# Value and denominator matmuls fused: blocks of ones inside the V layout of an encoder layer

## The chip, the cores and the metric

The kernel runs on the 8 cores of one Trainium2 chip. Each core works on one of the 8 sequences of the batch with the same program and shares nothing with the others. The metric is the device time of the slowest core, in microseconds (us).

## What is computed

A hybrid encoder layer: an input projection, two attention branches with 8 query heads and 2 key/value heads each, output gates, a merge and a LayerNorm. Cut to what matters here:

```python
# branch A: windowed (|t-s| <= 128), with a sink logit per head
s = einsum(q, k) * dh**-0.5 - slopes * dist          # masked outside the window
p = exp(s - m); denom = sum(p) + exp(sink - m)
ya = ((p / denom) @ v) * silu(za)
# branch B: over all 2048 positions, q and k normalised and rotated
yb = (softmax(einsum(q, k) * dh**-0.5) @ v) * silu(zb)
y  = (sigmoid(ga + b) * (ya @ w_proj_a) + sigmoid(gb + b) * (yb @ w_proj_b)) @ w_out
out = layer_norm(alpha * x + y)
```

Both attentions are computed without a running maximum: a numerator, exp(s) times V, a denominator, exp(s) times ones, and their quotient.

## The kernel before

The program is written as one list of operations in program order. A small recorder (`Sched`) finds who reads and writes what and puts semaphore waits between the engines; it reorders nothing, so each engine works through its operations in the order of the code. PE does the matmuls, ACT the exponentials, DVE and POOL the elementwise work, SP issues DMAs.

**Tensors.** Features stand on partitions. Query heads are paired: heads c and c+4 (c = 0 to 3) share the 128 partitions, the first in the lower half, the second in the upper half. `V` holds, for each of 16 key tiles of 128 positions, 256 columns: 64 for each of the two A heads and 64 for each of the two B heads. `ONES` is a separate 128 x 64 block. PSUM has eight banks; 0 to 3 hold scores in two sets of two, 4 to 7 the sums: for group `it` the numerators of both heads in bank 4 + it%2, the denominators in 6 + it%2. `SZ` holds the silu gates and takes the gated results.

**Stage A** (229 to 344 us) runs over c and over 16 key tiles j. A step is the scores of the next tile (two matmuls, one for each half), `a_exp` (exp on ACT, then the multiply with the position bias on DVE, into one of 4 slots of `PTA`), and `a_pv` two tiles back: up to 3 matmuls for each head with V, then as many with `ONES`, 64 output columns each, the lower head into the lower half of a bank and the upper one into the upper half. Every fourth tile ends a group, and the epilogue follows at once in program order: Ln with the sink as bias and Exp of -1 on ACT, which makes the reciprocal, then two multiplies on DVE, by the reciprocal and by `SZ`. `E2` holds its intermediates.

**Stage B** (344 to 634 us) runs over c, 4 chunks Q of 512 queries, and 16 key tiles. A step is the scores of the next tile, one exp over both heads (1024 columns) into one of two slots of `PTB`, two matmuls with V and two with `ONES`. After 16 tiles the epilogue does a DVE reciprocal and two multiplies. Nothing else is on DVE in B.

**Stage C** (634 to 802 us) computes gates and projections; a chunk is 24 matmuls of 512 columns into banks 0 to 3 or 4 to 7 in turn, then two Sigmoids and two multiplies. Its temporaries lie where the epilogue's do, so `switch`, a small memset on DVE, holds them until the last epilogue is done. A last stage applies `w_out` and the LayerNorm.

In the timeline every matmul has line 249, every activation line 258 and every tensor_tensor line 261, since helpers record them; they are told apart by operands: `PS<-QR` are scores, `PS<-TT,QR` are products with V, `PS<-TT,ONES` the denominators.

Of the kernel before, what the change touches and what calls it, by code (L numbers as in the profile page):

```python
# [8 lines left out]
F32 = mybir.dt.float32  # L9
BF16 = mybir.dt.bfloat16  # L10
# [163 lines left out]
def build_program(dbg=None):  # L174
# [19 lines left out]
    with contextlib.ExitStack() as es:  # L194
        def sb(name, shape, dt):
            return es.enter_context(nc.sbuf_tensor(name, shape, dt))

        XT = sb("XT", [128, 8, SEQ], BF16)
        SZ = sb("SZ", [128, 8, SEQ], BF16)
        QR = sb("QR", [128, 24576], BF16)  # L200
        WROT = sb("WROT", [128, 2, 8, 512], BF16)
# [43 lines left out]
        def tsl(n, w=512):  # L245
            return slice(n * w, (n + 1) * w)
# [54 lines left out]
        s.op("pool", lambda e: e.memset(ONES[:], 1.0), writes=[("ONES",)])  # L301
        act(ESINK[:], CV[:, 16:20], AF.Exp, reads=[("CV",)], writes=[("ESINK",)])

# [8 lines left out]
        def evac_rms(bank, n, gcol, dst, dst_key):  # L312
            inst = pipe_rr[0] % 2
            pipe_rr[0] += 1
            tsq, tu, tb = TSQ[:, inst, :], T1[3 * inst + 1], T1[3 * inst + 2]
            ksq, ku, kb_ = ("TSQ", inst), ("T1", 3 * inst + 1), ("T1", 3 * inst + 2)
            bm, br = 4 + inst, 6 + inst
# [66 lines left out]
        for pos in range(5):  # L384
            g = WSEQ[pos]
            slot = pos % 2
            if pos >= 1:
                load_w(WSEQ[pos + 1], (pos + 1) % 2)
            for n in range(4):
                for f in range(4):  # L390
                    kd = group_kinds[g][f]
                    if kd is None:
                        continue
                    inproj_chunk(slot, f, n, kd[0], kd[1])
            if g == 1:
                flush_rms(0)
                for t in range(16):
                    bank = next_bank()
                    for kc in range(8):
                        mm(PS[:, bank, 0:256], XT[:, kc, tsl(t, 128)], WROT[:, slot, kc, 256:512],  # L400
                           kc == 0, kc == 7, reads=[("W", slot, kc // 4), ("XT", t // 4, kc // 4)], writes=[("PS", bank)])
                    s.op("dve", (lambda t, bank: lambda e: e.tensor_copy(out=V[:, t, :], in_=PS[:, bank, 0:256]))(t, bank),
                         reads=[("PS", bank), RG_QR], writes=[("V", t)])

# [62 lines left out]
        def a_pv(c, n):  # L467
            it = c * 4 + n // 4
            ob, db = 4 + it % 2, 6 + it % 2
            js = [j for j in (n - 1, n, n + 1) if 0 <= j < 16]  # L470
            for lhs_kind, bank in (("v", ob), ("ones", db)):
                for h2 in range(2):
                    orow = slice(h2 * 64, h2 * 64 + 64)
                    for idx, j in enumerate(js):
                        qs_j = max(j - 1, 0) * 128
                        col = n * 128 - qs_j
                        lhs = V[:, j, h2 * 64:(h2 + 1) * 64] if lhs_kind == "v" else ONES[:, 0:64]
                        mm(PS[orow, bank, tsl(n % 4, 128)], lhs, PTA[:, j % 4, h2, col:col + 128],
                           idx == 0, idx == len(js) - 1,
                           reads=[("V", j), ("ONES",), ("PTA", j % 4), RG_QR, RG_TT], writes=[("PS", bank)])  # L480
# [26 lines left out]
        def b_rest(c, Q, j, sbk):  # L507
            slot = bstep[0] % 2
            bstep[0] += 1
            act(PTB[:, slot, :, :], PS[:, sbk:sbk + 2, :], AF.Exp, reads=[("PS", sbk), ("PS", sbk + 1), RG_TT],  # L510
                writes=[("PTB", slot)], scale=0.125)
            it = c * 4 + Q
            ob, db = 4 + it % 2, 6 + it % 2
            for h2 in range(2):
                orow = slice(h2 * 64, h2 * 64 + 64)
                mm(PS[orow, ob, :], V[:, j, 128 + h2 * 64:128 + (h2 + 1) * 64], PTB[:, slot, h2, :], j == 0, j == 15,
                   reads=[("V", j), ("PTB", slot), RG_QR, RG_TT], writes=[("PS", ob)])
            for h2 in range(2):
                orow = slice(h2 * 64, h2 * 64 + 64)
                mm(PS[orow, db, :], ONES[:, 0:64], PTB[:, slot, h2, :], j == 0, j == 15,  # L520
                   reads=[("ONES",), ("PTB", slot), RG_TT], writes=[("PS", db)])
# [207 lines left out]
```

How the kernel before makes its waits and increments, by code:

```python
        def run_stream(e, engobj):  # L118
            waited = {}
            def wait(semkey, sem, val):
                if waited.get(semkey, 0) >= val:
                    return
                waited[semkey] = val
                engobj.wait_ge(sem, val)
            for o in streams[e]:
                for d in o.deps:
                    p = ops[d]
                    if p.dma:
                        wait(("d",) + p.dsem, dsems[p.dsem[0]][p.dsem[1]], p.dval)
                    elif self._need_sync(p, o):
                        wait(("e", p.eng), esem[p.eng], p.cnt)
                if o.dma:
                    sem = dsems[o.dsem[0]][o.dsem[1]]
                    if o.dval > 16:
                        wait(("d",) + o.dsem, sem, o.dval - 16)
                    o.fn(engobj).then_inc(sem, 16)
                else:
                    ins = o.fn(engobj)
                    if o.signal:
                        ins.then_inc(esem[e], 1)
            if e in DMA_POOL:
                last = {}
                for o in streams[e]:
                    if o.dma:
                        last[o.dsem] = o.dval
                for k, v in last.items():
                    wait(("d",) + k, dsems[k[0]][k[1]], v)
```

## Time and profile before

| | |
|---|---|
| time, median of 3 runs | 898.68 us (898.53 to 898.84) |
| profiled execution | 898.35 us, span of its slowest core 896.8 us |
| spans of the eight cores | 893.4 to 896.8 us |
| busy: PE, ACT, DVE, POOL | 726.4, 450.5, 312.4, 172.6 us |
| matmul instructions | 4208, of which 880 with V and 880 with `ONES` |

The profile is one execution, read on its slowest core. A row of the timeline merges equal neighbours: start, time from the first start to the last end, engine, line, operation, tiles, array shape for matmuls (rows x columns), operand shape, count, and in brackets the engine's idle time before it and what ended that. Matmuls are pipelined and their ends are modelled, so the distance between starts tells their pace. PEld is the weight load.

### The profile page before, as it was taken

Reading aid. Unit: us, or ns where it says so; the run is one execution under the profiler, and the core shown is the slowest. Engines: PE = TensorE matmul, PEld = TensorE weight load, DVE = VectorE, ACT = ScalarE, POOL = GpSimd, SP = SyncE. Lnnn points to the kernel's source line nnn. Section 1 sums busy time; section 2 is a strip of 40 time slices with the busy share of each in tenths; the row PEclk is TensorE's granted clock in tenths of the full one; section 3 lists DMA queues with packets and bytes.
Section 4 is the critical chain, followed back from the end, with each engine's and each line's share of the span. In section 5 each row is a group of like instructions: output and inputs, shape, how many; then the busy total and the mean of one; then the engine's idle time right before and its main releaser. Section 6 shows DMA issues by size and latency. Waiting matters only on the chain.

```text
span 896.8 us, 12863 instructions; the slowest of 8 cores (893.4 to 896.8 us)
## 1 busy us (share of the span) xinstructions
PE 726.4 (81%) x4208; PEld 295.9 (33%) x4208; DVE 312.4 (35%) x425; ACT 450.5 (50%) x562; POOL 172.6 (19%) x140
## 2 busy tenths in 40 slices
PE   0789999888667677888888888888999999999750
PEld 0234447332334442222222222222344444444320
DVE  0000345555454441232223222322322222227885
ACT  0223021333555667888889988889422222213332
POOL 4000033555300000000000000000122232225666
PEclk9989999999665757999999999999999999999995
DMA  9973330300590000000000000000003030014653
GB/s 195 157 112 48 47 48 2 47 1 0 68 168 1 2 1 1 1 1 1 1 1 1 1 1 1 1 1 1 1 1 48 1 48 1 1 43 169 210 194 135
DMA packets 21648, 39.50 MB, mean 44 GB/s; under 512 B 1232, under 2 KB 14672, under 8 KB 21328
## 3 DMA queue, kind: packets, MB, share of 16 engines
q0 software_dynamic: 16112, 18.61, 14.9%
q1 hardware_dynamic: 5472, 20.07, 6.8%
q8 instruction: 35, 0.57, 0.3%
q14 instruction: 29, 0.24, 0.1%
HBM read 48.91 MB, written 8.39 MB: 64 GB/s over the span
## 4 chain that ended last, share of the span: by engine, by line
PE 55%; ACT 22%; DVE 9%; issue 7%; DMA 5%; POOL 2%; ACTq 1%; DVEq 0%; POOLq 0%
PE PS L249 55%; ACT TT L258 18%; DMA XT<-xT 5%; DVE TT L261 2%; ACT CW L258 2%; DVE STT L604 2%; DVE CW L320 2%; DVE TT L598 2%; ACT TSQ L258 1%; DVE TUR L324 1%; ACT SM L258 1%; ACTq L125 1%; POOL TT L261 0%; POOL XT L275 0%; POOL WROT L281 0%
## 5 line engine op out<-in xcount | busy, mean ns | idle before, releaser
L258 ACT ACTIVATE TT<-PS 128x1024 bf16<-128x1024 f32 (+2 forms) x320 | 300.4, 973 | 64.8 <-PE PS L249 62.6
L249 PE MATMUL PS<-XT,WROT 128*128 128x512 bf16 x1088 | 248.9, 385 | 31.5 <-DMA XT<-xT 31.5
L249 PE MATMUL PS<-TT,QR 128*64 128x512 bf16 (+1 forms) x880 | 144.4, 350 | 71.0 <-ACT TT L258 47.9
L249 PEld LDWEIGHTS PS<-XT,WROT 128*128 128x128 bf16 x1088 | 107.1, 99 | 170.1 <-issue 49.6
L249 PE MATMUL PS<-QR 64*128 64x512 bf16 (+2 forms) x640 | 129.0, 402 | 16.5 <-ACT TT L258 16.4
L249 PE MATMUL PS<-TT,ONES 128*64 128x512 bf16 (+1 forms) x880 | 141.8, 345 | 0.0
L261 POOL TENSOR_TENSOR QR<-TT 128x512 bf16<-128x512 f32 x32 | 40.5, 1267 | 522.1 <-DVE TT L261 522.1
L436 DVE RECIPROCAL TT<-PS 128x512 f32<-128x512 f32 x16 | 53.7, 3357 | 216.2 <-PE PS L249 216.2
L261 DVE TENSOR_TENSOR TT<-PS,TT 128x512 f32<-128x512 f32 x96 | 66.2, 691 | 147.8 <-PE PS L249 115.2
L249 PEld LDWEIGHTS PS<-TT,QR 128*64 128x64 bf16 x880 | 60.6, 122 | 156.2 <-issue 156.2
L258 ACT ACTIVATE TT<-PS,CV 128x512 f32<-128x512 f32 x64 | 43.8, 688 | 114.4 <-PE PS L249 114.4
L249 PEld LDWEIGHTS PS<-QR 64*128 64x128 bf16 x640 | 31.2, 94 | 135.6 <-issue 135.5
L249 PE MATMUL PS<-CW,QR 128*128 128x512 bf16 x256 | 56.7, 379 | 11.3 <-DVE TT L598 11.3
L249 PEld LDWEIGHTS PS<-TT,ONES 128*64 128x64 bf16 x880 | 63.1, 130 | 0.0
L249 PE MATMUL PS<-SZ,CW 128*128 128x512 bf16 x256 | 60.5, 379 | 0.0
L353 DVE CAST QR<-PS 128x512 bf16<-128x512 f32 x16 | 11.1, 692 | 104.4 <-PE PS L249 104.4
L261 POOL TENSOR_TENSOR TT<-TT,LNG 128x1024 f32<-128x1024 f32 x16 | 37.6, 2350 | 34.1 <-ACT TT L258 34.0
L261 DVE TENSOR_TENSOR TT<-TT 128x768 bf16<-128x768 bf16 (+1 forms) x64 | 32.7, 538 | 27.3 <-ACT TT L258 27.2
L258 ACT ACTIVATE SZ<-PS 128x512 bf16<-128x512 f32 x32 | 19.1, 597 | 41.1 <-PE PS L249 41.0
L249 PEld LDWEIGHTS PS<-CW,QR 128*128 128x128 bf16 x256 | 24.5, 98 | 43.4 <-issue 15.0
L258 ACT ACTIVATE CW<-PS 128x512 f32<-128x512 f32 x20 | 11.9, 597 | 51.6 <-PE PS L249 40.9
L249 PEld LDWEIGHTS PS<-SZ,CW 128*128 128x128 bf16 x256 | 25.0, 98 | 30.2
(43 smaller groups left out, 409.4 us busy)
## 6 DMA issues: line engine op xcount, KB each, us to landing
WROT<-win POOLq DMA_DIRECT2D x18, 512.0 KB, 10.1
TT<-x SPq DMA_DIRECT2D x16, 512.0 KB, 3.8
out<-TT SPq DMA_DIRECT2D x16, 512.0 KB, 2.8
XT<-xT POOLq DMA_DIRECT2D x8, 512.0 KB, 34.9
CW<-wo POOLq DMA_DIRECT2D x1, 2048.0 KB, 29.6
CW<-cos SPq DMA_DIRECT2D x1, 1024.0 KB, 8.3
CW<-sin SPq DMA_DIRECT2D x1, 1024.0 KB, 12.0
CW<-wpa POOLq DMA_DIRECT2D x1, 1024.0 KB, 12.4
```

The source lines that it names most:

```text
L125: engobj.wait_ge(sem, val)
L249: s.op("pe", lambda e: e.matmul(out, lhsT=lhsT, rhs=rhs, start=start, stop=stop), reads=reads, writes=writes)
L258: s.op("act", lambda e: e.activation(out=out, in_=in_, func=func, **kw), reads=reads, writes=writes)
L261: s.op(eng, lambda e: e.tensor_tensor(out=out, in0=in0, in1=in1, op=op), reads=reads, writes=writes)
L320: s.op("dve", lambda e: e.tensor_scalar_mul(out=tu, in0=pb, scalar1=CV[:, gcol:gcol + 1]), reads=[("PS", bank), ("CV",), RG_CW, ksq], writ ...
L324: s.op("dve", lambda e: e.tensor_copy(out=tur, in_=tu), reads=[ku], writes=[kur])
L353: s.op("dve", lambda e: e.tensor_copy(out=dst, in_=pb), reads=[("PS", bank), RG_QR], writes=[("QA", c, n)])
L436: s.op("dve", lambda e: e.reciprocal(out=e0, in_=PS[:, db, :]), reads=[("PS", db), RG_TT], writes=[k0])
L598: s.op("dve", lambda e: e.scalar_tensor_tensor(out=r4v, in0=x4v, scalar=DN_ALPHA, in1=PS[:, yb0:yb0 + 2, :], op0=ALU.mult, op1=ALU.add), r ...
L604: s.op("dve", (lambda h: lambda e: e.bn_stats(out=STT[:, inst, 6 * h:6 * h + 6], in_=r4[:, tsl(h)]))(h), reads=[kr], writes=[("STT", inst, ...
```

## The change

`V` gets 448 columns for each key tile, seven blocks of 64: blocks 0 and 2 are V of the two A heads with ones in block 1 between them, blocks 4 and 6 are V of the two B heads with ones in block 5, and block 3 is not written. One full-width matmul then takes 128 neighbouring columns: V and ones for the lower head, ones and V for the upper head. So a head's sum and denominator come from one matmul, in one bank: `be` has the lower head's sum in its lower half and its denominator in the upper half, `bo` has the upper head's denominator in its lower half and its sum in the upper half.

A denominator thus stands on the other half of the partitions than its sum. The epilogue makes the two reciprocals on half the partitions each, sends each to the other half by an SP DMA of 64 x 512 floats, multiplies the two halves apart, and then by `SZ`. The sinks stand in swapped order too (`ESINK`, columns 4 to 7). Beside it `TSQ` and `MATSR` lose their own buffers, with the copy that filled the latter.

```diff
-            ob, db = 4 + it % 2, 6 + it % 2
+            be = 4 + 2 * (it % 2)
+            bo = be + 1
...
+            for h2, bank in ((0, be), (1, bo)):
+                for idx, j in enumerate(js):
...
+                    lhs = V[:, j, 0:128] if h2 == 0 else V[:, j, 64:192]
+                    mm(PS[:, bank, tsl(n % 4, 128)], lhs, PTA[:, j % 4, h2, col:col + 128],
...
+            mm(PS[:, be, :], V[:, j, 256:384], PTB[:, slot, 0, :], j == 0, j == 15,
...
+            mm(PS[:, bo, :], V[:, j, 320:448], PTB[:, slot, 1, :], j == 0, j == 15,
...
             if sink:
-                act(e0, PS[:, db, :], AF.Ln, reads=[("PS", db), ("ESINK",), RG_TT], writes=[k0],
-                    bias=ESINK[:, c:c + 1], scale=1.0)
-                act(e0, e0, AF.Exp, reads=[k0], writes=[k0], scale=-1.0)
+                act(rr[hi], PS[hi, be, :], AF.Ln, reads=[("PS", be), ("ESINKSW",), RG_TT], writes=[krr[1]],
+                    bias=ESINK[hi, 4 + c:5 + c], scale=1.0)
+                act(rr[hi], rr[hi], AF.Exp, reads=[krr[1]], writes=[krr[1]], scale=-1.0)
+                act(rr[lo], PS[lo, bo, :], AF.Ln, reads=[("PS", bo), ("ESINKSW",), RG_TT], writes=[krr[0]],
+                    bias=ESINK[lo, 4 + c:5 + c], scale=1.0)
+                act(rr[lo], rr[lo], AF.Exp, reads=[krr[0]], writes=[krr[0]], scale=-1.0)
...
+                s.op("dve", lambda e: e.reciprocal(out=rr[hi], in_=PS[hi, be, :]), reads=[("PS", be), RG_TT],
+                     writes=[krr[1]])
+                s.op("dve", lambda e: e.reciprocal(out=rr[lo], in_=PS[lo, bo, :]), reads=[("PS", bo), RG_TT],
+                     writes=[krr[0]])
+            s.op("sp", lambda e: e.dma_start(out=rs[lo], in_=rr[hi]), reads=[krr[1], RG_TT], writes=[krs[0]], dma=True)
+            s.op("sp", lambda e: e.dma_start(out=rs[hi], in_=rr[lo]), reads=[krr[0], RG_TT], writes=[krs[1]], dma=True)
+            tt("dve", rr[lo], PS[lo, be, :], rs[lo], ALU.mult, reads=[("PS", be), krs[0], RG_TT], writes=[krr[0]])
+            tt("dve", rr[hi], PS[hi, bo, :], rs[hi], ALU.mult, reads=[("PS", bo), krs[1], RG_TT], writes=[krr[1]])
```

On DVE in stage A, from its start over the first group's epilogue, before (`TT<-TT` are the bias multiplies, `TT<-PS,TT` the multiply by the reciprocal, `SZ<-TT,SZ` the gating; `ds_sp` are semaphores of SP's DMAs, `es_act` is ACT's):

```order
L268 MEMSET SCR 128x1 [waits ds_sp2,es_act,es_dve,es_pool]
L261 TENSOR_TENSOR TT<-TT 128x2x256 [waits ds_pool0,es_act]
L261 TENSOR_TENSOR TT<-TT 128x768 [waits es_act] x5
L261 TENSOR_TENSOR TT<-PS,TT 128x512 [waits es_pe,es_act]
L261 TENSOR_TENSOR SZ<-TT,SZ 128x512 [waits es_dve]
L261 TENSOR_TENSOR TT<-TT 128x768 [waits es_act] x4
```

The same place on DVE now:

```order
L266 MEMSET SCR 128x1 [waits ds_sp2,es_act,es_dve,es_pool]
L259 TENSOR_TENSOR TT<-TT 128x2x256 [waits ds_pool0,es_act]
L259 TENSOR_TENSOR TT<-TT 128x768 [waits es_act] x5
L259 TENSOR_TENSOR TT<-PS,TT 64x512 [waits es_pe,es_act,ds_sp6,ds_sp7]
L259 TENSOR_TENSOR TT<-PS,TT 64x512 [waits es_pe]
L259 TENSOR_TENSOR SZ<-TT,SZ 128x512 [waits es_dve]
L259 TENSOR_TENSOR TT<-TT 128x768 [waits es_act] x4
```

The first of the two half-height multiplies waits for both DMAs of the epilogue, and the next four bias multiplies stand behind it.

On ACT at the same place, before (`PS,ESINK` is the Ln with the sink, `TT<-TT` its Exp, `TT<-PS` the exps of the steps):

```order
L258 ACTIVATE TT<-PS 128x768 x5
L258 ACTIVATE TT<-PS,ESINK 128x512
L258 ACTIVATE TT<-TT 128x512
L258 ACTIVATE TT<-PS 128x768 x4
L258 ACTIVATE TT<-PS,ESINK 128x512
```

And ACT now:

```order
L256 ACTIVATE TT<-PS 128x768 x5
L256 ACTIVATE TT<-PS,ESINK 64x512
L256 ACTIVATE TT<-TT 64x512
L256 ACTIVATE TT<-PS,ESINK 64x512
L256 ACTIVATE TT<-TT 64x512
L256 ACTIVATE TT<-PS 128x768 x4
```

Four half-height activations stand where two full ones stood, ahead of the same four exps.

On DVE at the end of stage B, over the last epilogue into stage C (`SCR` is the switch, the rows behind it are stage C's first multiplies), before:

```order
L436 RECIPROCAL TT<-PS 128x512 [waits es_pe]
L261 TENSOR_TENSOR TT<-PS,TT 128x512 [waits es_dve]
L261 TENSOR_TENSOR SZ<-TT,SZ 128x512 [waits es_dve]
L268 MEMSET SCR 128x1 [waits es_act,es_dve]
L268 MEMSET SCR 128x1
L261 TENSOR_TENSOR TT<-PS,TT 128x512 [waits es_dve,es_pe,es_act]
```

And now:

```order
L441 RECIPROCAL TT<-PS 64x512 [waits es_pe]
L443 RECIPROCAL TT<-PS 64x512 [waits es_pe]
L259 TENSOR_TENSOR TT<-PS,TT 64x512 [waits es_dve,ds_sp8,ds_sp9]
L259 TENSOR_TENSOR TT<-PS,TT 64x512
L259 TENSOR_TENSOR SZ<-TT,SZ 128x512 [waits es_dve]
L266 MEMSET SCR 128x1 [waits es_act,es_dve]
L266 MEMSET SCR 128x1
L259 TENSOR_TENSOR TT<-PS,TT 128x512 [waits es_dve,es_pe,es_act]
```

Two reciprocals, a wait for two DMAs and three multiplies now stand ahead of the switch.

## Rows read from the trace of the kernel before

**Rows 1.** Stretches: from:to, length, busy (count) of each engine, PEclk, DMA, GB/s

```profile
229.00:344.00 115.00, 77.99 (x872) 46.26 (x868) 55.00 (x99) 69.82 (x100) 5.20 (x6) 0.62 0.32 47
344.00:634.00 290.00, 239.52 (x1530) 67.67 (x1528) 71.13 (x45) 250.79 (x254) 0.00 (x0) 0.99 0.00 1
634.00:802.00 168.00, 168.00 (x781) 76.19 (x780) 48.88 (x69) 45.09 (x65) 43.27 (x36) 1.00 0.09 13
272.60:280.00 7.40, 5.84 (x60) 3.40 (x58) 3.71 (x7) 4.62 (x7) 0.00 (x0) 0.50 0.01 2
```

**Rows 2.** Timeline of ACT in stage A, one group from Ln to Ln

```profile
272.67 0.69 ACT L258 ACTIVATE TT<-PS,ESINK 128x512 f32<-128x512 f32 x1 [0.45 <-PE PS L249]
273.45 0.63 ACT L258 ACTIVATE TT<-TT 128x512 f32<-128x512 f32 x1
273.98 1.49 ACT L258 ACTIVATE TT<-PS 128x768 bf16<-128x768 f32 x2
...
279.71 0.69 ACT L258 ACTIVATE TT<-PS,ESINK 128x512 f32<-128x512 f32 x1 [0.45 <-PE PS L249]
```

**Rows 3.** Timeline of DVE in the same group

```profile
274.18 0.69 DVE L261 TENSOR_TENSOR TT<-PS,TT 128x512 f32<-128x512 f32 x1 [1.30 <-ACT TT L258]
274.97 0.69 DVE L261 TENSOR_TENSOR SZ<-TT,SZ 128x512 bf16<-128x512 f32 x1
275.58 1.02 DVE L261 TENSOR_TENSOR TT<-TT 128x768 bf16<-128x768 bf16 x2
```

**Rows 4.** Timeline of PE in the same group

```profile
276.28 0.32 PE L249 MATMUL PS<-TT,QR 128*64 128x128 bf16 x2 [0.51 <-DVE TT L261]
...
277.06 0.50 PE L249 MATMUL PS<-QR 64*128 64x384 bf16 x2
...
278.29 0.50 PE L249 MATMUL PS<-QR 64*128 64x384 bf16 x2
```

**Rows 5.** Waits of PE: total us, times, longest us

```profile
PE PS L249 <- DVE TT L261: 18.6, 20, 2.7
```

**Rows 6.** The page: DMA share in 40 slices; DMA issues, KB, median us to landing

```profile
DMA  9973330300590000000000000000003030014653
...
out<-TT SPq DMA_DIRECT2D x16, 512.0 KB, 2.8
...
MATS<-mats SPq DMA_DIRECT2D x1, 128.0 KB, 3.7
CV<-cvec SPq DMA_DIRECT2D x1, 16.0 KB, 1.9
```

**Rows 7.** Timeline of stage B, one loop of two steps, PE and ACT

```profile
561.00 1.94 ACT L258 ACTIVATE TT<-PS 128x1024 bf16<-128x1024 f32 x2 [0.32 <-PE PS L249]
...
562.17 0.41 PE L249 MATMUL PS<-TT,QR 128*64 128x512 bf16 x2 [0.40 <-ACT TT L258]
...
562.38 0.41 PE L249 MATMUL PS<-TT,ONES 128*64 128x512 bf16 x2
...
562.72 0.39 PE L249 MATMUL PS<-QR 64*128 64x512 bf16 x2
...
563.26 1.94 ACT L258 ACTIVATE TT<-PS 128x1024 bf16<-128x1024 f32 x2 [0.32 <-PE PS L249]
```

**Rows 8.** Timeline of PE: V projection; last full-width matmuls before the first scores

```profile
145.80 6.39 PE L249 MATMUL PS<-WROT,XT 128*128 128x256 bf16 x57
...
227.38 1.52 PE L249 MATMUL PS<-TUR,MATSR 128*128 128x512 f32 x2 [0.36 <-DVE TUR L324]
228.83 0.40 PE L249 MATMUL PS<-QR 64*128 64x256 bf16 x2
```

**Rows 9.** Timeline of the seam from stage B to stage C

```profile
634.02 3.63 PE L249 MATMUL PS<-XT,WROT 128*128 128x512 bf16 x16
634.19 3.36 DVE L436 RECIPROCAL TT<-PS 128x512 f32<-128x512 f32 x1 [13.14 <-PE PS L249]
...
639.47 1.28 ACT L258 ACT_TABLE_LOAD   x1 [6.15 <-PE PS L249]
```

More of the change, by code:

```diff
@@ L300, in build_program @@
                  reads=[RG_TT], writes=[("BIAS", hf)], dma=True)
-        s.op("pool", lambda e: e.memset(ONES[:], 1.0), writes=[("ONES",)])
-        act(ESINK[:], CV[:, 16:20], AF.Exp, reads=[("CV",)], writes=[("ESINK",)])
+        s.op("pool", lambda e: e.memset(V7[:, :, 1, :], 1.0), reads=[RG_QR], writes=[("ONES", 0)])
+        s.op("pool", lambda e: e.memset(V7[:, :, 5, :], 1.0), reads=[RG_QR], writes=[("ONES", 1)])
+        act(ESINK[:, 0:4], CV[:, 16:20], AF.Exp, reads=[("CV",)], writes=[("ESINK",)])
+        act(ESINK[:, 4:8], CV[:, 22:26], AF.Exp, reads=[("CV",)], writes=[("ESINKSW",)])
         bank_rr = [0]
@@ L314, in evac_rms @@
             pipe_rr[0] += 1
[L315 to L316 removed]
+            tsq, tu, tb = T1[3 * inst], T1[3 * inst + 1], T1[3 * inst + 2]
+            ksq, ku, kb_ = ("T1", 3 * inst), ("T1", 3 * inst + 1), ("T1", 3 * inst + 2)
             bm, br = 4 + inst, 6 + inst
@@ L401, in build_program @@
                            kc == 0, kc == 7, reads=[("W", slot, kc // 4), ("XT", t // 4, kc // 4)], writes=[("PS", bank)])
-                    s.op("dve", (lambda t, bank: lambda e: e.tensor_copy(out=V[:, t, :], in_=PS[:, bank, 0:256]))(t, bank),
-                         reads=[("PS", bank), RG_QR], writes=[("V", t)])
+                    s.op("dve", (lambda t, bank: lambda e: e.tensor_copy(
+                        out=V7[:, t, 0:7:2, :], in_=PS[:, bank, 0:256].rearrange("p (b f) -> p b f", b=4)))(t, bank),
+                        reads=[("PS", bank), RG_QR], writes=[("V", t)])
         flush_rms(0)
@@ L468, in a_pv @@
             it = c * 4 + n // 4
-            ob, db = 4 + it % 2, 6 + it % 2
+            be = 4 + 2 * (it % 2)
+            bo = be + 1
             js = [j for j in (n - 1, n, n + 1) if 0 <= j < 16]
[L471 to L480, printed above, removed]
+            for h2, bank in ((0, be), (1, bo)):
+                for idx, j in enumerate(js):
+                    qs_j = max(j - 1, 0) * 128
+                    col = n * 128 - qs_j
+                    lhs = V[:, j, 0:128] if h2 == 0 else V[:, j, 64:192]
+                    mm(PS[:, bank, tsl(n % 4, 128)], lhs, PTA[:, j % 4, h2, col:col + 128],
+                       idx == 0, idx == len(js) - 1,
+                       reads=[("V", j), ("ONES", 0), ("PTA", j % 4), RG_QR, RG_TT], writes=[("PS", bank)])
             if n % 4 == 3:
-                epilogue(ob, db, 0, c, n // 4, True)
+                epilogue(be, bo, 0, c, n // 4, True)
         for c in range(4):
@@ L512, in b_rest @@
             it = c * 4 + Q
[L513 to L521, printed above, removed]
+            be = 4 + 2 * (it % 2)
+            bo = be + 1
+            mm(PS[:, be, :], V[:, j, 256:384], PTB[:, slot, 0, :], j == 0, j == 15,
+               reads=[("V", j), ("ONES", 1), ("PTB", slot), RG_QR, RG_TT], writes=[("PS", be)])
+            mm(PS[:, bo, :], V[:, j, 320:448], PTB[:, slot, 1, :], j == 0, j == 15,
+               reads=[("V", j), ("ONES", 1), ("PTB", slot), RG_QR, RG_TT], writes=[("PS", bo)])
             if j == 15:
-                epilogue(ob, db, 1, c, Q, False)
+                epilogue(be, bo, 1, c, Q, False)
         seq = [(c, Q, j) for c in range(4) for Q in range(4) for j in range(16)]
```

32 lines of the change are left out of this document (16 added, 16 removed).

## Prediction, made before the changed kernel ran

> **What bounds the kernel now.** Read the stretches first [rows 1]. In stage A (229 to 344 us, windowed attention) PE is busy 78 of 115 us at a mean granted clock of 0.62, a mix of its two levels 1.2 and 2.4 GHz, and no engine is full. In stage B (344 to 634 us, global attention) ACT is busy 251 of 290 us and PE 240 at clock 0.99. In stage C (634 to 802 us, gates and projections) PE is busy throughout. So each stage has its own limit, and the change touches A and B and the seam between B and C.
>
> In A look at one group of four steps, from one Ln of the epilogue to the next: 272.67 to 279.71, 7.04 us [rows 2]. The epilogue's Ln and Exp stand on ACT ahead of the next exp, and its two multiplies stand on DVE ahead of the bias multiplies of the steps to come [rows 3]. The bias multiply ends the last wait: at 276.28 PE has idled 0.51 us for DVE [rows 4], and from there to the next Ln PE works without a gap, 1.23 us a step (277.06 to 278.29). Over the run PE waited 20 times, 18.6 us, for DVE multiplies [rows 5]. Thus whatever delays the bias multiply delays the group.
>
> In B two steps make a loop of 2.26 us (561.00 to 563.26): exp, the two PV matmuls, the two ones matmuls, the scores matmuls two steps on, exp again [rows 7]. ACT starts two exps at 563.26 and idles 0.32 us before them for PE. From the PV pair's start to the scores' start are 0.55 us (562.17 to 562.72), and these stand in the loop.
>
> **The fused matmuls, B.** The name of the change suggests half the PE work, since 1760 narrow matmuls become 880 wide ones. The rows say otherwise: a pair of 64-column matmuls is one row of 0.41 us, and the next pair starts 0.21 us after it [rows 7], which is what one full-width 512-column matmul takes: sixteen of them, C's first, fill 3.63 us with a last one of 0.38, a pitch of 0.217 [rows 9]. Both members of a pair run beside each other on the two halves of the array. Two pairs and two fused matmuls thus both stream for 0.43 us. The Trainium skill states the same rule against this change (TensorEngine Tiling, Key Properties: tiles operate independently); had the pairs run one after the other, fusing would save 2 x 0.21 us in 256 steps, 109 us, and by the rule and the row it saves nothing of that.
>
> What can be won is the rest of the 0.55 us, the turn from wide rows to the 64-row scores. The ones pair's row ends at 562.79 and the scores start 0.07 before [rows 7]; a full-width matmul before scores does the same, 228.90 against 228.83 [rows 8]. So the turn costs the same after a fused matmul: 0.217 to the second, 0.38 to its end, less 0.07, is 0.53 against 0.55. I take 0.03 us (the ones pair's second member starts slightly late) for each of 128 loops: **-3.8 us**. Bounds: no turn at all gives 0.55 - 0.43 = 0.12, -15.4 us; an equal turn and no offset gives 0. Weight loads cost nothing: in the V projection 57 matmuls of 256 columns, each with its own 128-column load, take 6.39 us, 0.11 us each [rows 8], so such loads keep up with A's 128-column matmuls at the lower clock too.
>
> **The epilogue, A: the main term.** The denominators now land on the other half of the partitions, so each epilogue computes two half-height reciprocals, sends both through SP as DMAs, and multiplies two half-height pieces before the gating multiply. No row shows a 64-partition ACT or DVE operation. I price one like 128 partitions with the same 512 elements each, because each partition still has its 512 to go through; the other end, half the price, is a rival below. The order shows that the first multiply waits for both DMAs.
>
> Before, from Ln: to Exp 0.78, to the PSUM multiply 0.73, to the gating multiply 0.79, to the bias multiply 0.61, together 2.91 us (272.67 to 275.58) [rows 2, 3]. Now:
> - Ln to Exp 0.78, Exp to the second Ln 0.53 (as 273.45 to 273.98), second Ln to its Exp 0.78: 2.09.
> - the second Exp to SP's issue 0.73, as that Exp to the DVE start.
> - issue to landing, 128 KB in 2 KB pieces. Between 1.9 us (16 KB, 128 bytes a partition) and 2.8 (512 KB out of the same tile, 4 KB a partition) [rows 6]; 2 KB a partition lies halfway, **2.3**. A dearer bound is 3.7, 128 KB at the start.
> - 0.1 to DVE, 0.61 between two independent multiplies, 0.79 to the gating one, 0.61 to the bias one: 2.11.
>
> The sum is 7.23 us, 4.32 later. What is queued behind: the bias multiplies on DVE, behind them PV on PE; ACT's next exp starts 1.31 later too, which the longer DVE wait covers. A group takes 11.4 us, and in it PE has 4.9 us of work, ACT 5.9, DVE 4.5, so nothing else comes last. What PE can do during the wait (scores, one PV, scores) it did there before too, so none of the 4.32 is hidden. There are 16 groups; the last one has only B behind it, which doesn't use DVE in its steps: 15 x 4.32 = **+64.8 us**. The PSUM banks of a group come free at about 6 us after its Ln and are needed a group later, at over 11: no wait.
>
> Until 269 us the DMA engines are also loading the later weights (fifth and ninth tenths in the page's line) [rows 6]. At the kernel's start, equally loaded, 128 KB took 3.7 instead of 2.3; about three groups fall there: 3 x 1.4 = **+4.2 us**. Both ends: 0 and three times that.
>
> **The seam from B to C.** In B itself the longer epilogue (two reciprocals of 3.36 us, DMA, three multiplies, some 11.5 us) hides under the 16 steps, 8 x 2.26 = 18.1 us, until its banks are wanted again, and DVE is busy 71 of 290 us there [rows 1]. At the end of B that cover is gone. Before, C's matmuls ran through while the reciprocal started at 634.19 [rows 9]. Now: second reciprocal to 641.0, landing at 643.4, first multiply free of its bank at 644.2, last one at 645.7. C's chunks take 24 matmuls of 0.217, so the second, begun at 639.2, wants that bank after 16 of them, at 642.7, and waits 1.6 us. Its third wants bank 0, whose gate waits for the table load (639.47 before, now 646.0, 1.28 long) and 0.7 us of Sigmoid: 648.0 where PE is otherwise done at 646.0, 2.1 more. Together **+3.7 us**; from 0 to 8.
>
> **The rest** costs nothing measurable: two memsets instead of one stand on POOL in the first 100 us ahead of weight loads that are due much later; the copy of the constants, the separate TSQ buffer and the strided V cast lie under PE's full first stage.
>
> **Sum.** The profiled execution took 898.35 us (span 896.8), 0.04% under the median of 898.68. 898.35 + 64.8 + 4.2 + 3.7 - 3.8 = 967.3, forecast **967**. That is slower by 7.6%.
>
> **Rivals.**
> - *The DMA is dear everywhere*: 3.7 us in every group, 15 x 1.4 = 21 in place of 4.2: 984. For it: the only 128 KB row. Against: that one ran beside the first loads, while A's second half has no other DMA.
> - *Half-height operations take half*: about 1.0 us less on ACT and 0.7 on DVE in each group, 25 us in all, and the seam nearly free: 940. For it: nothing; against: the 128-partition rows follow the elements of one partition.
> - *Faster*: PE could fill the wait. It decides whether the bias multiply is ever last: if the epilogue's chain had 4.3 us of slack in a group, A would cost nothing and B could win its full 15.4, with the seam 887. Against it stands the 0.51 us idle for DVE in the very group whose chain is lengthened [rows 4], that is, no slack at all.
> - *Fusing brings no PE time*, the change not doing what it says, is part of the forecast, by the paired rows.
>
> A rule that would act through the clock: the Trainium skill (TensorE: Matmul & The Clock Gate, HAM oscillation) says that idle gaps put PE back to 1.2 GHz. In A the group used above already stands at 0.50, the lower level, all through [rows 1], so the sum doesn't need it.
>
> **How the numbers follow.** Forecast 78%, dear DMA 10%, half price 7%, faster 3%, within 0.2% 2% (the same mechanism with nearly full slack). About 0.2% is what a measurement of this kernel can tell from no change. The low end: landing at 1.9 (-6.0), no contention (-4.2), B's full gain (-11.6): 945. The high end: dear DMA 984, and contention in three groups beyond it. I give 944 to 988; it leaves out the half price and the faster cases. Slower by over 0.2% is 95%, faster 3%.
>
> **What would show it.** Right: groups of A from Ln to Ln at 11 to 12 us, DVE idle in them for an SP DMA, A some 65 us longer; ACT's loop in B at 2.23 us; the scores still 0.07 before the modelled end of the fused matmul; PE idle twice after the end of B; issue to landing near 2.3. Wrong: PE idle in A unchanged, or waiting for ACT or banks instead; 64x512 rows on DVE near 0.35; a loop of 2.14 in B.

## The result, and the profile after

The changed kernel takes **968.23 us** (median of 10 runs) where the kernel before took 898.62 beside it: a ratio of **1.0778**, 95% interval 1.0766 to 1.0789. The forecast was 967. The profiled execution spans 966.3 us on its slowest core, against 896.8 before. Some executions of these kernels are some per cent longer, at a lower granted clock on one die or both; the ratios leave them out.

Stage A is counted here from its first scores matmul to B's, B to the first chunk of C, C to the output projection (D); mean of the eight cores, in us (the first stretch of [rows 1] is core 7's and runs 3.4 us into B, which starts there at 340.6):

| | start to A | A | B | C | D |
|---|---|---|---|---|---|
| before | 228.7 | 110.4 | 293.5 | 165.7 | 96.7 |
| after | 229.0 | 179.2 | 290.6 | 169.3 | 96.8 |
| difference | +0.3 | **+68.8** | **-2.9** | **+3.6** | 0 |
| forecast | 0 | +69.0 | -3.8 | +3.7 | 0 |

The stretches of the slowest core after, which answer to [rows 1] (from:to, length, busy time and count of PE, PEld, DVE, ACT, POOL, granted clock, DMA share, GB/s):

```profile
229.00:409.00 180.00, 72.94 (x496) 39.62 (x496) 63.10 (x112) 86.35 (x126) 5.19 (x6) 0.57 0.29 52
409.00:698.80 289.80, 235.35 (x1021) 58.23 (x1022) 133.78 (x78) 254.89 (x259) 0.00 (x0) 0.99 0.07 15
698.80:868.00 169.20, 166.04 (x770) 74.96 (x769) 52.01 (x70) 44.93 (x65) 42.09 (x35) 1.00 0.11 15
```

In A, PE is busy 73 us of 180: it has no more to do than before, it stands. In B, DVE has nearly twice its work (133.78 against 71.13) and ACT is still the full engine, so that work is hidden.

One group of A after, from Ln to Ln, as timelines of four engines; it answers to [rows 2 to 4]. ACT:

```profile
333.59 0.68 ACT L256 ACTIVATE TT<-PS,ESINK 64x512 f32<-64x512 f32 x1 [0.27 <-PE PS L247]
334.37 0.63 ACT L256 ACTIVATE TT<-TT 64x512 f32<-64x512 f32 x1
335.02 0.68 ACT L256 ACTIVATE TT<-PS,ESINK 64x512 f32<-64x512 f32 x1
335.79 0.63 ACT L256 ACTIVATE TT<-TT 64x512 f32<-64x512 f32 x1
336.33 1.48 ACT L256 ACTIVATE TT<-PS 128x768 bf16<-128x768 f32 x2
...
344.33 0.68 ACT L256 ACTIVATE TT<-PS,ESINK 64x512 f32<-64x512 f32 x1 [0.27 <-PE PS L247]
```

SP's queue, the two DMAs of the same group:

```profile
335.08 0.47 SPq L445 DMA_DIRECT2D TT<-TT  x1
336.49 0.46 SPq L446 DMA_DIRECT2D TT<-TT  x1
```

DVE, from the first multiply to the bias multiply:

```profile
338.78 1.41 DVE L259 TENSOR_TENSOR TT<-PS,TT 64x512 f32<-64x512 f32 x2 [4.79 <-DMA TT<-TT]
340.29 0.69 DVE L259 TENSOR_TENSOR SZ<-TT,SZ 128x512 bf16<-128x512 f32 x1
340.90 1.02 DVE L259 TENSOR_TENSOR TT<-TT 128x768 bf16<-128x768 bf16 x2
```

PE, from the PV matmuls cut off by the wait to the PV of the next Ln:

```profile
337.70 0.40 PE L247 MATMUL PS<-TT,QR 128*128 128x128 bf16 x2
341.60 0.59 PE L247 MATMUL PS<-TT,QR 128*128 128x128 bf16 x4 [3.50 <-DVE TT L259]
342.11 0.50 PE L247 MATMUL PS<-QR 64*128 64x384 bf16 x2
343.30 0.50 PE L247 MATMUL PS<-QR 64*128 64x384 bf16 x2
343.73 0.82 PE L247 MATMUL PS<-TT,QR 128*128 128x128 bf16 x6
```

From Ln to the bias multiply are now 340.90 - 333.59 = 7.31 us, where 2.91 were. DVE idles 4.79 us for the second DMA, issued at 336.49, and PE then idles 3.50 for the bias multiply. The waits over the run (total us, times, longest), answering to [rows 5]:

```profile
PE PS L247 <- DVE TT L259: 79.0, 21, 9.1
DVE TT L259 <- DMA TT<-TT: 133.4, 32, 10.4
```

The page's row of the new DMAs (KB, median us from issue to landing), beside [rows 6]:

```profile
TT<-TT SPq DMA_DIRECT2D x64, 128.0 KB, 2.2
```

PE's wait for DVE multiplies grew by 60 us, nearly all of it in A. DVE's wait for the DMAs is counted over A's and B's epilogues together; its longest, 10.4 us, is the first group's, taken up below (`e5_late`). Most of the rest of A's +68.8 is PE's wait for ACT, here in stage A on core 3, after and before:

```profile
PE PS L247 <- ACT TT L256: 29.1, 16, 2.7
PE PS L249 <- ACT TT L258: 15.3, 17, 1.6
```

Stage B's loop after, ACT and PE, answering to [rows 7]:

```profile
559.81 2.04 ACT L256 ACTIVATE TT<-PS 128x1024 bf16<-128x1024 f32 x2 [0.19 <-PE PS L247]
560.97 0.59 PE L247 MATMUL PS<-TT,QR 128*128 128x512 bf16 x2 [0.30 <-ACT TT L256]
561.50 0.39 PE L247 MATMUL PS<-QR 64*128 64x512 bf16 x2
562.03 2.04 ACT L256 ACTIVATE TT<-PS 128x1024 bf16<-128x1024 f32 x2 [0.19 <-PE PS L247]
```

Two fused matmuls stand where four narrow ones did, and from their start to the scores are 0.53 us instead of 0.55: the loop is 562.03 - 559.81 = 2.22, where 2.26 were. Halving the count of these matmuls bought 0.04 us in this loop, 0.03 in the mean over B (4.2 us in 128 loops, `e1_a_old`).

The seam after, answering to [rows 9]:

```profile
698.75 3.62 PE L247 MATMUL PS<-XT,WROT 128*128 128x512 bf16 x16
698.80 3.36 DVE L441 RECIPROCAL TT<-PS 64x512 f32<-64x512 f32 x1 [6.45 <-PE PS L247]
702.19 3.35 DVE L443 RECIPROCAL TT<-PS 64x512 f32<-64x512 f32 x1
...
707.93 1.41 DVE L259 TENSOR_TENSOR TT<-PS,TT 64x512 f32<-64x512 f32 x2 [2.38 <-DMA TT<-TT]
708.76 1.89 PE L247 MATMUL PS<-SZ,CW 128*128 128x512 bf16 x8 [1.21 <-DVE TT L259]
...
710.46 1.28 ACT L256 ACT_TABLE_LOAD   x1 [12.28 <-DVE SCR L266]
...
712.59 3.61 PE L247 MATMUL PS<-XT,WROT 128*128 128x512 bf16 x16 [1.94 <-ACT TT L256]
```

PE, which ran through before, stands twice: 1.21 us for the bank that the first multiply frees, 1.94 for the bank behind the late table load.

### The profile page after: what moved, and what is told of

The parts are those of the page before. It is cut to its first block, busy times and chain, and to the rows that moved or that the text cites. A ratio compares the mean times of both kernels' runs of the same rounds, so it can differ in the third digit from the quotient of the medians.

```text
span 966.3 us, 11581 instructions; the slowest of 8 cores (963.0 to 966.3 us)
## 1 busy us (share of the span) xinstructions
PE 716.9 (74%) x3328; PEld 279.5 (29%) x3328; DVE 388.1 (40%) x472; ACT 472.0 (49%) x595; POOL 174.2 (18%) x141
## 4 chain that ended last, share of the span: by engine, by line
PE 46%; ACT 21%; DVE 10%; DMA 10%; issue 9%; POOL 2%; ACTq 0%; DVEq 0%; SPq 0%; POOLq 0%
PE PS L247 46%; ACT TT L256 17%; DMA TT<-TT 5%; DMA XT<-xT 4%; DVE TT L259 3%; ACT CW L256 3%; DVE STT L612 2%; DVE TT L606 2%; DVE CW L319 1%; DVE TUR L323 1%; POOL TT L259 1%; ACT SM L256 1%; DMA TT<-x 1%; ACTq L125 0%; DVEq L125 0%
## 5 line engine op out<-in xcount | busy, mean ns | idle before, releaser
L247 PE MATMUL PS<-TT,QR 128*128 128x512 bf16 (+1 forms) x880 | 202.6, 346 | 132.4 <-DVE TT L259 77.8
L259 DVE TENSOR_TENSOR TT<-PS,TT 64x512 f32<-64x512 f32 (+1 forms) x128 | 88.1, 690 | 249.0 <-DMA TT<-TT 133.4
L247 PEld LDWEIGHTS PS<-TT,QR 128*128 128x128 bf16 x880 | 66.6, 111 | 222.1 <-issue 221.6
L441 DVE RECIPROCAL TT<-PS 64x512 f32<-64x512 f32 x16 | 53.8, 3361 | 112.5 <-PE PS L247 112.5
L256 ACT ACTIVATE CW<-PS 128x512 f32<-128x512 f32 x40 | 23.6, 590 | 96.1 <-PE PS L247 85.4
L443 DVE RECIPROCAL TT<-PS 64x512 f32<-64x512 f32 x16 | 53.6, 3350 | 0.5
L256 ACT ACTIVATE TT<-PS,ESINK 64x512 f32<-64x512 f32 x32 | 21.8, 682 | 26.0 <-PE PS L247 25.6
```

Source lines behind the costliest of these rows:

```text
L247: s.op("pe", lambda e: e.matmul(out, lhsT=lhsT, rhs=rhs, start=start, stop=stop), reads=reads, writes=writes)
L256: s.op("act", lambda e: e.activation(out=out, in_=in_, func=func, **kw), reads=reads, writes=writes)
L259: s.op(eng, lambda e: e.tensor_tensor(out=out, in0=in0, in1=in1, op=op), reads=reads, writes=writes)
L441: s.op("dve", lambda e: e.reciprocal(out=rr[hi], in_=PS[hi, be, :]), reads=[("PS", be), RG_TT], writes=[krr[1]])
L443: s.op("dve", lambda e: e.reciprocal(out=rr[lo], in_=PS[lo, bo, :]), reads=[("PS", bo), RG_TT], writes=[krr[0]])
```

## Experiments

The theory: the longer chain Ln, Exp, DMA, multiplies stands on DVE ahead of the bias multiplies, so A pays for its length and its place in the queue; fusing the matmuls as such costs and brings next to nothing. Twelve kernels were run. Diffs are against the changed kernel unless said, cut to their core; "from before" means the old matmuls and epilogue on `V`'s new layout. Ratios are to the kernel before, run beside each (897 to 901 us). Timelines, waits and stretches of the experiments are core 3's, the stage times are means of the eight cores.

**A's old matmuls and epilogue, B as changed** (`e1_a_old`) **and the reverse** (`e2_b_old`).

```diff
 # e1: a_pv and A's epilogue from before; e2: b_pv and B's epilogue from before
-    lhs = V[:, j, 0:128] if h2 == 0 else V[:, j, 64:192]
+    lhs = V[:, j, h2*128:h2*128+64] if kind == "v" else V[:, j, 64:128]
```

> Stage A goes back to separate value and denominator matmuls, its full-height epilogue and no DMA; stage B stays fused with its exchange by DMA. My theory (A's longer epilogue chain is the whole loss): A 110 us as before the change, B 290.6 (2.9 less than before), the seam and C 3.5 more than before, together 899 us, within 0.3% of the kernel before. Rival 1 (full-width matmuls, the wider V layout or the extra SP traffic slow the kernel everywhere): 905 or more, with B or C longer than in the changed kernel.

Measured: 897.08 us, ratio 0.9990 (0.9980 to 1.0000). A 110.5, B 289.3 (-4.2), C 169.3 (+3.6).

> The mirror image: stage A fused with its exchange, stage B with separate matmuls and its old epilogue. My theory: A 179 us, B 293.5, C 165.7, together 967.5 us, as slow as the changed kernel. Rival 1 (part of the loss sits in B and at the seam): 955 or less.

Measured: 969.50, ratio 1.0801 (1.0786 to 1.0816). A 178.6, B 296.6, C 165.7.

So the loss sits in A alone. B's gain and the seam's loss belong to B's half of the change and nearly cancel. That e2's B is 3.2 us longer than before, with the old code in B, is A's last epilogue reaching into it: all of it lies before B's first reciprocal, and on core 5 B's first matmuls with ones wait 1.52 us (at 414.77) for the multiply that frees bank 6, which B's old code wants at once and its fused code doesn't.

**Nothing fused, only the DMAs** (`e3_detour`): the kernel before, in which A's full-height reciprocal goes through the same two SP DMAs, without a swap.

```diff
+ for r in (slice(0, 64), slice(64, 128)):      # A only
+     sp.dma_start(out=e1[r], in_=e0[r])
- tt("dve", e1, PS[:, ob, :], e0, ALU.mult, ...)
+ tt("dve", e0, PS[:, ob, :], e1, ALU.mult, ...)
```

> Both stages with separate matmuls; only stage A's reciprocal, computed by the two full-height activations of the kernel before, goes through two SP DMAs of 64 x 512 floats into another buffer before the multiply reads it. No matmul is fused. My theory (the wait on DVE is what costs): Ln to bias multiply 0.78 + 0.73 + 0.46 (second issue) + 2.3 + 0.1 + 0.79 + 0.61 = 5.8 us instead of 2.91, 2.9 more in 15 groups, 43, and about 10 for the first two groups that meet the weight loads: 950 us. Rival 1 (the fused matmuls themselves cost): within 5 us of 898.6.

Measured: 955.16, ratio 1.0642 (1.0626 to 1.0658); A 167.8. The detour alone makes 57.4 of the 68.8 us, with no fused matmul in the kernel; DVE stands for it in each group:

```profile
341.24 0.69 DVE L267 TENSOR_TENSOR TT<-PS,TT 128x512 f32<-128x512 f32 x1 [4.19 <-DMA TT<-TT]
```

57.4 is a little more than the 43 and 10 us that were expected. The remaining 11.4 us are 0.80 in an ordinary group (10.74 against 9.94): the chain from Ln to the bias multiply is 1.50 longer with the half-height pieces (7.31 against 5.81), and the fused kernel gives 0.70 of that back behind it, as worked out further down.

**The same work, moved back in the queue** (`e4_defer`): A's three multiplies are issued on DVE three steps later, behind bias multiplies.

```diff
-    tt("dve", rr[lo], ...); tt("dve", rr[hi], ...); tt("dve", dst, ...)
+    late.append((astep[0] + 3, multiplies))   # A only; issued between a_exp and a_pv
```

> The changed kernel with all its matmuls, activations, DMAs and multiplies; in stage A the three DVE multiplies of an epilogue stand three steps later in program order, behind the bias multiplies of those steps. My theory (the loss is the place in DVE's queue): a group needs 6 to 7.5 us instead of 10.8, A 105 to 125 us, 895 to 915 in all. Rival 2 (the chain's own length, or the DMAs, hold PE through the banks or the clock wherever the multiplies stand): A stays above 165, over 950 us.

Measured: 916.49, ratio 1.0215 (1.0199 to 1.0231); A 128.7. Every instruction and DMA of the changed kernel is there, and 50.5 of the 68.8 us are gone: for the larger part it was the place in the queue, not the work. The other 18.3 us stay. A is a little longer than the 105 to 125 expected, and so is the time (895 to 915).

**The later weights loaded after A** (`e5_late`), which takes the contention away.

```diff
-    gpsimd.dma_start(out=WPA, ...)   # ahead of A
+    gpsimd.dma_start(out=WPA, ...)   # behind A, ahead of B
```

> The changed kernel, but the loads of the three later weights (4 MB in all, which before and after the change start at the beginning of stage A) start when stage A's last bias multiply is done. My theory (the first two groups of A take 16.4 and 15.5 us instead of 10.8 because their exchange stands in the DMA engines behind those loads): both groups at 10.8 to 12, about 10 us less, 958 us; one load of input weights still starts inside A. Rival 3 (the first groups are slow for another reason, a cold start of the stage): 968 us, first groups unchanged.

Measured: 959.83, ratio 1.0648 (1.0630 to 1.0667); A 169.3. The first two groups take 10.7 and 11.0 us where they took 16.0 and 15.5 (mean of the cores); the other thirteen don't change (139.3 and 139.5 us in sum). DVE's timeline in the first two groups of the changed kernel:

```profile
247.27 1.41 DVE L259 TENSOR_TENSOR TT<-PS,TT 64x512 f32<-64x512 f32 x2 [10.42 <-DMA TT<-TT]
...
262.50 1.41 DVE L259 TENSOR_TENSOR TT<-PS,TT 64x512 f32<-64x512 f32 x2 [9.28 <-DMA TT<-TT]
```

And in the first group here:

```profile
243.59 1.41 DVE L267 TENSOR_TENSOR TT<-PS,TT 64x512 f32<-64x512 f32 x2 [4.80 <-DMA TT<-TT]
```

The DMAs themselves show why (KB, median us from issue to landing): the changed kernel's first group, its second, and the last group here, which now meets the loads:

```profile
TT<-TT SPq DMA_DIRECT2D x2, 128.0 KB, 7.8
TT<-TT SPq DMA_DIRECT2D x2, 128.0 KB, 6.6
TT<-TT SPq DMA_DIRECT2D x2, 128.0 KB, 6.9
```

The first group's land after 2.2 us here. Contention is real and costs 9.7 us, all in two groups, and the slow landing moves with the loads.

**No DMA at all** (`e6_no_dma`): ACT and DVE read the denominators on one half of the partitions and write straight to the other.

```diff
-    act(rr[hi], PS[hi, be, :], AF.Ln, ...); act(rr[hi], rr[hi], AF.Exp, ...)
-    sp.dma_start(out=rs[lo], in_=rr[hi])
+    act(rs[lo], PS[hi, be, :], AF.Ln, ...); act(rs[lo], rs[lo], AF.Exp, ...)
```

> The changed kernel without the exchange: the activations and reciprocals read their half of a bank and write straight to the other half of the partitions, so no DMA is left in A and B; matmuls, activations, multiplies and their places in the queues are those of the changed kernel. My theory: the chain from Ln to bias multiply is 7.3 - 2.3 = 5.0 us, 2.1 more than before the change, less 0.7 that the earlier Ln and the two PV matmuls run ahead give back: a group near 8.5, A 110 + 15 x 1.4 + 1.5 = 133 us, no slow first groups, the seam 1 us: 917 us. Rival 4 (the DMAs cost little, the two more activations and the extra multiply are the loss): A above 150, over 935 us.

Measured: 913.71, ratio 1.0138 (1.0122 to 1.0154); A 124.6. The timeline of ACT and DVE in one group, from its Ln at 308.68:

```profile
308.68 0.69 ACT L264 ACTIVATE TT<-PS,ESINK 64x512 f32<-64x512 f32 x1 [0.27 <-PE PS L255]
...
310.19 0.68 DVE L267 TENSOR_TENSOR TT<-PS,TT 64x512 f32<-64x512 f32 x1 [1.12 <-ACT TT L264]
311.62 0.69 DVE L267 TENSOR_TENSOR TT<-PS,TT 64x512 f32<-64x512 f32 x1 [0.74 <-ACT TT L264]
312.42 0.69 DVE L267 TENSOR_TENSOR SZ<-TT,SZ 128x512 bf16<-128x512 f32 x1
313.03 1.02 DVE L267 TENSOR_TENSOR TT<-TT 128x768 bf16<-128x768 bf16 x2
```

The chain is 4.35 us (308.68 to 313.03), 2.96 shorter than 7.31, and the ordinary group is 7.78, 2.96 shorter than 10.74: the group follows the chain one to one. It was expected near 8.5 and is 0.7 less, and A is 8 us under the 133 expected.

**The two together** (`e7_a_old_b_nodma`): A from before, B fused and without the DMA.

```diff
-    sp.dma_start(out=rs[lo], in_=rr[hi]); sp.dma_start(out=rs[hi], in_=rr[lo])   # B
+    reciprocal(out=rs[lo], in_=PS[hi, be, :]); reciprocal(out=rs[hi], in_=PS[lo, bo, :])
 # A: a_pv and epilogue from before
```

> Stage A as before the change, stage B fused, and its reciprocals written straight to the other half, without DMA. My theory: A 110, B 4 less than before, the seam costs 1 instead of 3.5, since the second reciprocal ends at 7 us after the first's start and the bank is wanted 8.5 after it: 894.5 us, 0.3 to 0.5% under the kernel before. Rival 1 (the seam's cost is the two reciprocals, not the DMA): 897, as with the DMA.

Measured: 897.77 us (median of three), ratio 0.9957 (0.9937 to 0.9977) to 901.35 for the kernel before. A 111.2, B 289.3, and the seam +1.2 where the DMA made it +3.6. That is the mean of the first four cores, the other four being 2.1 us longer there, as in all four kernels of that round; in e9 to e12, with the same code in B and C, it is +1.2 on all eight. So the rival, by which the DMA doesn't matter there, falls. What stays comes with the second reciprocal and the third multiply; PE waits 0.96 us behind the table load (core 0).

**And A's old epilogue one step later** (`e8_a_old_later`), activations and multiplies.

```diff
 # against e7
-    front(); back()                            # activations; multiplies
+    late.append((astep[0] + 1, front)); late.append((astep[0] + 1, back))
```

> As the run before it, and stage A's whole old epilogue (Ln, Exp and both multiplies) stands one step later in program order, behind the next step's exp and bias multiply. My theory (what stands ahead of the bias multiply in the queues is what A pays, also in the kernel before): groups of 5 to 6 us instead of 7, A 85 to 97 us, 870 to 882 in all. Rival 5 (the old epilogue was hidden and A is bound by PE at its lower clock): A at 107 or more, 892 or more.

Measured: 893.47, ratio 0.9911 (0.9896 to 0.9925); A 106.7. Faster than both kernels, and a miss: A should have been 85 to 97, and both figures lie at the bounds of its rival, by which PE at its lower clock is what limits A (107 or more, 892 or more). DVE and PE in one group:

```profile
293.61 0.69 DVE L267 TENSOR_TENSOR SZ<-TT,SZ 128x512 bf16<-128x512 f32 x1
...
294.22 1.02 DVE L267 TENSOR_TENSOR TT<-TT 128x768 bf16<-128x768 bf16 x2
...
294.92 0.85 PE L255 MATMUL PS<-TT,QR 128*64 128x128 bf16 x10 [0.79 <-DVE TT L267]
```

The bias multiplies still stand behind the gating multiply; one step only moved the whole queue. So the rival isn't decided yet.

**Where the rest sits: fused or not, activations early or late.** Four kernels without DMAs, all with B fused and A's multiplies three steps later:

| | A's activations at their place | one step later |
|---|---|---|
| A not fused | `e10_a_back3` | `e9_a_later3` |
| A fused | `e11_fused_back3` | `e12_fused_later3` |

```diff
 # against e7 (A not fused) and e6 (A fused)
-    front(); back()
+    front()                                    # e9, e12: late, one step
+    late.append((astep[0] + 3, back))
```

> Stage A with separate ones matmuls, reciprocals one step later and both multiplies three steps later; B fused and shifted. In the kernel with the whole epilogue one step later the bias multiplies still stood behind the gating multiply, and PE waited 0.8 us for DVE and 0.8 us for ACT in a group. Theory (what is queued ahead of the bias multiplies sets stage A): the DVE wait goes, the ACT wait stays; A 97 to 103 us against 106.65, time 884 to 890. Rival (PE at its lower clock is the bound of A by now): A stays at 106 or above, time 893 or more.

Measured: **876.89**, ratio **0.9754** (0.9742 to 0.9767); A 91.7. The fastest of all, 2.5% under the kernel before, and below what was expected (A 97 to 103, 884 to 890). The rival, A at 106 or above, falls as it was put; the clock itself rose, as read below. Of the gain, 18.6 us are A's, which isn't fused here; B's 4.4 less the seam's 1.2 is what the fusion of B adds.

> As the run before, but the reciprocals of A at their old place and only the multiplies three steps later. Theory: only the two DVE multiplies ahead of the bias multiplies matter in the kernel before, since ACT's exp is awaited one step later; A 98 to 104 us, time 885 to 891, like the run before. Rival (the two activations ahead of the exps are the next chain): A 107 or more, time 894 or more.

Measured: 889.06, ratio 0.9891 (0.9877 to 0.9905); A 104.3, at the edge of what was expected, and not like the run before: the two activations ahead of the exps matter too.

> Fused matmuls in A and B, halves shifted without a DMA, A's three multiplies three steps later. It differs from the run before in A's fusion alone. Theory (the fused matmuls themselves cost A nothing, only its longer epilogue does): A 2 to 12 us longer than in the run before, for two more activations in each of 16 groups, of which part is hidden: A 102 to 114, time 889 to 901. Rival (fused matmuls are dearer in A also without the chain): A 120 or more, time 907 or more.

Measured: 912.64, ratio 1.0157 (1.0144 to 1.0171); A 125.9. The theory named here falls, its rival holds.

> Fused matmuls in A and B, halves shifted without a DMA, the four half-height activations of A one step later and its multiplies three steps later: it differs in A's fusion alone from the kernel with unfused A and the same delays (A 91.7 us, 876.9). In the kernel with the activations at their old place fusion cost A 21.6 us (125.9 against 104.3), the price of two more activations (0.78 and 0.53 us) in 16 groups, 21.0, all of it on the path: PE stood 2.4 us for the exp behind them. Theory (the two activations are the price of fusing and ACT's queue ahead of the exps is on the path here too): A 107 to 116 us, time 892 to 901. Rival (one step later the exps no longer wait behind them): A 91 to 97, time 877 to 882. A third, that the fused matmuls run A at its lower clock, gives A over 116.

Measured: 905.08, ratio 1.0077 (1.0063 to 1.0091); A 119.6, 4 us over what was expected. That is where the third account, fused matmuls with A at its lower clock, put it (A over 116); it is taken up below.

The stretch of stage A (columns as above) in e8, not fused, all one step later:

```profile
229.00:336.00 107.00, 74.60 (x862) 44.56 (x862) 54.00 (x97) 66.24 (x96) 5.61 (x7) 0.66 0.34 50
```

In e9, not fused, activations one step and multiplies three steps later:

```profile
229.00:320.00 91.00, 63.67 (x866) 38.26 (x864) 52.95 (x97) 66.15 (x96) 5.69 (x7) 0.85 0.39 59
```

In e10, not fused, multiplies three steps later:

```profile
229.00:333.00 104.00, 76.81 (x866) 45.62 (x864) 53.10 (x97) 66.89 (x96) 5.19 (x6) 0.61 0.35 52
```

In e11, fused, multiplies three steps later:

```profile
229.00:355.00 126.00, 75.57 (x496) 40.18 (x496) 64.05 (x112) 88.44 (x127) 5.20 (x6) 0.51 0.29 43
```

In e12, fused, activations one step and multiplies three steps later:

```profile
229.00:348.00 119.00, 73.30 (x490) 38.49 (x488) 62.50 (x109) 89.03 (x126) 5.19 (x6) 0.57 0.29 45
```

Two things are read here. Fused or not, PE is busy about as long in e11 and e10 (75.57 us at clock 0.51, 76.81 at 0.61), but ACT has 22 us more to do when fused: two more activations of 0.68 and 0.63 in each of 16 groups, 21.0. Fusing costs A 125.9 - 104.3 = 21.6 us here, without a DMA and with the multiplies three steps later. In these stretches PE waits 25.7 us for ACT where e10's waits 14.2, and 24.9 for DVE where 12.2; but DVE's own wait for ACT grew alike, from 45.3 to 56.3. PE's timeline behind four of e11's activations (first row), and behind two of e10's (second):

```profile
304.97 0.50 PE L255 MATMUL PS<-QR 64*128 64x384 bf16 x2 [2.40 <-ACT TT L264]
...
291.53 0.34 PE L255 MATMUL PS<-QR 64*128 64x384 bf16 x2 [1.13 <-ACT TT L264]
```

The difference is 1.27 us, the two activations. But the sum isn't evenly spread: an ordinary group is 1.0 us longer than in e10, the one over a change of head pair 3.0 (11.9 against 8.9). There PE waits 1.3 us more for ACT (2.83 at 293.20, against 1.49) and 1.5 more for DVE (1.72 and 0.75, against 0.94), where the multiplies of two epilogues stand ahead of bias multiplies even so, 1.41 us by the two half-height ones instead of 0.68. So that the whole comes near 21.0 is in part chance.

And a stage that waits less may run at a higher clock. From e8 to e9, 16 us less by these stretches, PE waits 7.6 us less for DVE (17.8 to 10.2) and 1.8 more for ACT; the larger part, 10.9 us, is PE's busy time, at a mean granted clock of 0.85 instead of 0.66. From e9 to e12, 27.9 us, PE waits 10.5 us more for ACT (15.9 to 26.4) and 7.3 more for DVE (10.2 to 17.5), and is busy 9.6 us longer at a clock back at 0.57. The waits, 17.8 us, are near the 21.0 of the activations, and the lower clock of the third account is there too. Which came first, the gaps or the clock, these runs don't tell apart.

## Why the prediction was right, and where its terms were not

**The mechanism** held: the bias multiply was last in A, and the chain ahead of it set the group (e6 one to one, e4 by moving the queue, e3 without any fusion). The rows that forecast it were [rows 4], 0.51 us idle for DVE in a group with no slack.

**The chain**, 7.23 forecast, is 7.31. Half-height operations cost full price (0.68, 0.63, 0.69, reciprocals 3.36 and 3.35), so the half-price rival is out. A DMA took 2.2 us to land at the median where 2.3 was taken, so the dear-DMA rival is out as well. The Trainium skill (DMA: Bandwidth & Descriptors, Anatomy of one DMA) gives 2.0 us and the bytes at 436 GB/s for a DMA issued from GpSimd, by estimate 2.3 for 128 KB; these, issued from SP, agree with this estimate in the groups that meet no other load.

**Term too large: the group.** It was priced at the whole +4.32 for 15 groups. In the thirteen undisturbed ones A grew by 51.7 us (87.8 to 139.5, mean of the cores), 3.97 each (and from Ln to Ln they last 10.7 in the mean, 9.5 to 12.3, where the prediction named 11 to 12). The chain's +4.40 is given back in part behind it, where the prediction let everything run as before. In the group shown, from the bias multiply to the next Ln are 344.33 - 340.90 = 3.43 us where 279.71 - 275.58 = 4.13 stood [rows 2, 3], 0.70 less: the first Ln now needs only the lower head's bank, and starts 0.60 us after its step's PV (343.73) instead of 0.99 (278.72, the row below); two of the six fused matmuls are done before the wait (337.70), so the next scores follow 0.51 after it instead of 0.78; and a step takes 1.19 instead of 1.23. The shares differ from group to group. Over 15 groups this makes 59.6 instead of 64.8. PE before, at the PV ahead of the Ln at 279.71:

```profile
278.72 0.54 PE L249 MATMUL PS<-TT,QR 128*64 128x128 bf16 x6
```

**Term too small: contention.** Forecast 3 groups by 1.4, 4.2 us. It was two groups and 9.7 us (e5). Issued at the first group's start, the DMAs landed so late that DVE idled 10.42 us instead of 4.80. The row taken for the price, 3.7 us at the kernel's start [rows 6], was held for one of equally loaded engines and isn't: SP issued that DMA at 1.51 us, before the first weight load was issued (1.56). Beside loads under way the landing takes 6.6 to 7.8 us instead of 2.2; what in the DMA engines makes it so was not tested. The high bound given, three times the term, covers the sum.

The two errors nearly cancel, 5.2 too much and 5.5 too little; A's total, 0.2 us off, is luck, better than its terms deserve.

**B**: forecast -3.8, measured -4.2 with A's old code ahead (e1) and -2.9 behind the changed A, whose last epilogue isn't free as the prediction had it (two more activations ahead of B's exps; from the last Ln to B's first reciprocal 22.7 us instead of 21.3, mean of the cores). The row on paired matmuls decided this term, and the trace agrees with the rule that the prediction sets beside it from the Trainium skill (TensorEngine Tiling, Key Properties): narrow pairs already ran beside each other, and 512 fewer matmuls in B brought 4 us, not 109.

**The seam**: forecast 1.6 + 2.1, measured 1.21 + 1.94 us of PE's idle time and +3.6 in all; the 0.4 between is not idle time of PE and was not traced. Without the DMA it is +1.2 (e7).

**The clock**, which the sum left out, moved little: A's mean granted clock went from 0.62 to 0.57, and PE is busy 72.9 us in it instead of 76.2 (to 340.6, where B starts).

**The faster rival** had the right idea of where time could come from. Its condition, slack in the chain, isn't there in the changed kernel, but can be made: e9 makes it in the unfused A, keeps the fused B and beats the kernel before by 2.5%, nearly all of it by A's queue and not by the fusion. The old B with A's moved epilogue was not run.

## What to carry to other kernels

Before replacing two half-array matmuls by one full one, look in the trace whether their rows already overlap; where they do, count what the new layout costs the engines that read the result. An operation's price is set by what is queued behind it: the same epilogue cost A 69 us with its multiplies ahead of the bias multiplies and 18 with them three steps later. A forecast that comes out right should still be taken apart by stage and group, since two of its terms were off by 5 us each and hid one another.

## What was not expected of the hardware

- ACT and DVE write a 64-partition result to the other half of the partitions at the price of an unmoved one (activations 0.68 and 0.63, reciprocals 6.74 us for two, as with the DMA), so the exchange needs no DMA. The Trainium skill (Vector Engine (DVE) Microarchitecture Reference, section 3.8, bank-to-quadrant routing) says so for DVE: an operation on 33 to 64 partitions may write to the lower or the upper half. The trace agrees, and shows the same for ACT.
- Two 128 KB DMAs inside SBUF land 2.2 us after their issue alone and 7.8 beside the weight loads; DVE, which waits for them and the activations before them, idles 4.8 and 10.4 us.
- In stage A the mean granted clock moved from 0.61 to 0.85 between e10 and e9, which differ in the place of two activations alone, and with it 13 us of PE's busy time.
